# Down weights of the last expert group in column parts of 512, 256 and 256, its first partner scattered by halves, unused products moved

### What is the reference?

```python
# 256 tokens, D = 1024, 32 experts of width 256, two experts per token; all float32
h = h + token_mixer(rmsnorm(h, norm1_g), ...)          # attention, convolution and latent attention branches
hn = rmsnorm(h, norm2_g)
# route: best group of 4, then 2 of its 8 experts; e runs over the experts, rows over their tokens
y_e = (silu(x_e @ w_exp_gate[e]) * (x_e @ w_exp_up[e])) @ w_exp_down[e]
h = h + segment_sum(weight * y_e)
out = rmsnorm(h, final_g)                              # mean of squares over all 1024 columns
```

### What was edited?

The last group's four down matrices are loaded as columns 0 to 511 of all four, then columns 512 to 767 of all four, then columns 768 to 1023 of all four (12 transfers in place of 9). TensorE multiplies, scatters and lets ScalarE square each of these parts in turn, so the tail squares 256 columns per 128 tokens, and `early_sums` adds the earlier sums in four small ScalarE operations (two before). The first group's scatter is split in two halves around the product of the first 512 columns. The unused product behind the first group's down products is gone; one stands ahead of the last transposes and one behind them. The branch for overflowing experts is changed to match (left out here).

```diff
--- before.py
+++ after.py
@@ scratch columns @@
+        EARLY = MAXV[:, 2:4]
+        FIRST_HALF, NEXT_QUARTER, LAST_QUARTER = slice(0, 512), slice(512, 768), slice(768, D)
@@ SyncE: loads of the last group's four down matrices @@
-            def load_down_part(i, half, rows, signal):
-
-                cut = lambda ap: ap.rearrange("p (j d) -> p j d", j=2)[:, rows, half * 512:half * 512 + 512]
+            def load_down_part(i, columns, signal):
+
+                cut = lambda ap: ap.rearrange("p (j d) -> p j d", j=2)[:, :, columns]
                 sp.dma_start(cut(ring_slot(i % RING)), cut(e_down[expert[LOADS[i][0]]])).then_inc(signal, 16)
 
             for i in HALVED:
                 freed(i)
-                load_down_part(i, 0, slice(0, 2), s.last_first_half)
-            for i in HALVED[:-1]:
-                load_down_part(i, 1, slice(0, 2), exp_in[i % RING])
-            load_down_part(LAST - 1, 1, slice(0, 1), s.last_quarter)
-            load_down_part(LAST - 1, 1, slice(1, 2), exp_in[(LAST - 1) % RING])
+                load_down_part(i, FIRST_HALF, s.last_first_half)
+            for i in HALVED:
+                load_down_part(i, NEXT_QUARTER, s.last_third)
+            for i in HALVED:
+                load_down_part(i, LAST_QUARTER, exp_in[i % RING])
@@ ScalarE @@
-            act.wait_ge(s.half_added, 1)
-            square(0, 0, SS).then_inc(s.final_sq, 1)
+            def early_sums(signal, done):
+
+                for total, bias in ((SS, EPSV), (EARLY, None)):
+                    for t in range(TT):
+                        nc.scalar.activation(SUMV[:, t:t + 1], total[:, t:t + 1], ACT.Identity,
+                                             bias=SUMV[:, t:t + 1] if bias is None else bias, scale=1.0 / D).then_inc(signal, 1)
+                    done += TT
+                    act.wait_ge(signal, done)
+
+            for t in range(TT):
+                act.wait_ge(s.part_added, t + 1)
+                square(t, FIRST_HALF, SS[:, t:t + 1]).then_inc(s.final_sq, 1)
+            for t in range(TT):
+                act.wait_ge(s.part_added, TT + t + 1)
+                square(t, NEXT_QUARTER, EARLY[:, t:t + 1]).then_inc(s.final_sq, 1)
             act.wait_ge(s.y_ps, n * 4 + 4)
-            nc.scalar.activation(LAST_Y2[:, 0:T], STEP_Y[:, 0:T], ACT.Copy, scale=WS[:, 1:2]).then_inc(s.y_hi, 1)
-            act.wait_ge(s.half_added, 2)
-            square(1, 0, SS).then_inc(s.final_sq, 1)
+            nc.scalar.activation(LAST_Y2[:, T:2 * T], SPARE[:, 0:T], ACT.Copy, scale=WS[:, 1:2]).then_inc(s.y_hi, 1)
+            act.wait_ge(s.final_sq, 2 * TT)
+            early_sums(s.final_sq, 2 * TT)
...
-            act.wait_ge(s.final_sq, TT)
-            for t in range(TT):
-                nc.scalar.activation(SUMV[:, t:t + 1], SS[:, t:t + 1], ACT.Identity, bias=EPSV, scale=1.0 / D).then_inc(s.final_sq, 1)
+            act.wait_ge(s.final_sq, 4 * TT)
             for t in range(TT):
                 act.wait_ge(s.o_ps, count * 4 + (2 * GROUPS - 1 + t))
-                square(t, 1, MAXV).then_inc(s.final_sq, 1)
-                act.wait_ge(s.final_sq, 2 * TT + t + 1)
+                square(t, LAST_QUARTER, MAXV[:, t:t + 1]).then_inc(s.final_sq, 1)
+                act.wait_ge(s.final_sq, 4 * TT + t + 1)
@@ VectorE @@
             link(first_half(0))
             dve.wait_ge(s.last_ps, 1)
-            V.tensor_scalar(LAST_Y2[:, T:2 * T], SPARE[:, 0:T], WS[:, 1:2], None, ALU.mult).then_inc(s.y_split, 1)
+            V.tensor_scalar(LAST_Y2[:, 0:T], STEP_Y[:, 0:T], WS[:, 1:2], None, ALU.mult).then_inc(s.y_split, 1)
             dve.wait_ge(s.final_sq, 2)
             link(first_half(1))
@@ TensorE: last_step @@
                 hidden(n, 1)
+                pe.wait_ge(s.final_g_ready, 2)
+                keep_awake(1, 1)
                 hidden_t(n, 1)
-                pe.wait_ge(s.final_g_ready, 2)
+                keep_awake(1, 1)
                 down(n, 0, 0)
                 down(n, 0, 1)
 
                 pe.wait_ge(s.hidt_sb, n * 2 + 2)
-                keep_awake(0, 1)
+                scatter_half(n, 0, 0)
                 pe.wait_ge(s.last_first_half, 16 * len(HALVED))
-                last_product(HIDDEN[:, :], slice(0, 512), 0)
-                last_product(HIDDEN[:, :], slice(0, 512), 1).then_inc(s.y_ps, 1)
-                scatter(n, 0)
+                for j in range(2):
+                    ins = last_product(HIDDEN[:, :], FIRST_HALF, j)
+                ins.then_inc(s.y_ps, 1)
+                scatter_half(n, 0, 1)
                 pe.wait_ge(s.y_split, n * 4 + 3)
                 for t in range(TT):
                     lhs = SELT[:, 1, t * P:(t + 1) * P]
                     mm(ACC[2 * t][:, :], lhs, LAST_Y[:, 0, :], start=False, stop=False, skip_group_check=True)
-                    mm(ACC[2 * t][:, :], lhs, LAST_Y[:, 1, :], start=False, stop=True, skip_group_check=True).then_inc(s.half_added, 1)
-                for position, _, _ in tiles(n, 1)[:-1]:
+                    mm(ACC[2 * t][:, :], lhs, LAST_Y[:, 1, :], start=False, stop=True, skip_group_check=True).then_inc(s.part_added, 1)
+                pe.wait_ge(s.last_third, 16 * len(HALVED))
+                for j in range(2):
+                    ins = last_product(STEP_Y[:, 0:T], NEXT_QUARTER, j)
+                ins.then_inc(s.last_ps, 1)
+                pe.wait_ge(s.y_split, n * 4 + 4)
+                for t in range(TT):
+                    mm(ACC[2 * t + 1][:, 0:T], f32(SELT[:, 1, t * P:(t + 1) * P]), LAST_Y2[:, 0:T], start=False, stop=True,
+                       skip_group_check=True).then_inc(s.part_added, 1)
+                for position, _, _ in tiles(n, 1):
                     arrived(position, 2)
-                pe.wait_ge(s.last_quarter, 16)
-                last_product(STEP_Y[:, 0:T], slice(512, 768), 0)
-                last_product(SPARE[:, 0:T], slice(768, 1024), 0)
-                arrived(tiles(n, 1)[-1][0], 2)
-                last_product(STEP_Y[:, 0:T], slice(512, 768), 1).then_inc(s.y_ps, 1)
-                last_product(SPARE[:, 0:T], slice(768, 1024), 1).then_inc(s.last_ps, 1)
+                for j in range(2):
+                    ins = last_product(SPARE[:, 0:T], LAST_QUARTER, j)
+                ins.then_inc(s.y_ps, 1)
+                pe.wait_ge(s.y_hi, n * 4 + 4)
                 for t in range(TT):
-                    lhs = f32(SELT[:, 1, t * P:(t + 1) * P])
-                    pe.wait_ge(s.y_hi, n * 4 + 4)
-                    mm(ACC[2 * t + 1][:, 0:T], lhs, LAST_Y2[:, 0:T], start=False, stop=True, skip_group_check=True)
-                    pe.wait_ge(s.y_split, n * 4 + 4)
-                    mm(ACC[2 * t + 1][:, T:2 * T], lhs, LAST_Y2[:, T:2 * T], start=False, stop=True, skip_group_check=True)\
-                        .then_inc(s.o_ps, 1)
+                    pe.wait_ge(s.final_sq, TT + t + 1)
+                    mm(ACC[2 * t + 1][:, T:2 * T], f32(SELT[:, 1, t * P:(t + 1) * P]), LAST_Y2[:, T:2 * T], start=False, stop=True,
+                       skip_group_check=True).then_inc(s.o_ps, 1)
+            def scatter_part(n, pair, t, half):
+
+                after(pe, s.y_split, n * 4 + 2 * pair + half + 1)
+                lhs = SELT[:, pair, t * P:(t + 1) * P]
+                mm(ACC[2 * t + half][:, :], lhs, y_part(0, half), start=False, stop=False, skip_group_check=True)
+                ins = mm(ACC[2 * t + half][:, :], lhs, y_part(1, half), start=False, stop=True, skip_group_check=True)
+                if half:
+                    ins.then_inc(s.o_ps, 1)
+
+            def scatter_half(n, pair, half):
+
+                for t in range(TT):
+                    scatter_part(n, pair, t, half)
```

More of the change, by code:

```diff
@@ L158, in trunk_kernel @@
             wselt_ps selt_sb hid_ps half_hid_ps hid_t hid_ready hidt_ps hidt_sb y_ps y_hi y_split o_ps
-            last_first_half last_quarter last_ps half_added diagonal_ready final_g_ps final_g_ready final_sq final_root final_rstd first_half_out
+            last_first_half last_third last_ps part_added diagonal_ready final_g_ps final_g_ready final_sq final_root final_rstd first_half_out
             redone out_ready stored router_chain sel_part sel_chain step_chain x_chain acc_ready order_chain wsel_part
@@ L968, in _, with square @@
             nc.scalar.activation(LAST_Y[:, 0, :], HIDDEN[:, :], ACT.Copy, scale=WS[:, 1:2]).then_inc(s.y_hi, 1)
-            def square(t, half, total):
-                return nc.scalar.activation(SQUARES[2 * half + t], ACC[2 * t + half][:, :], ACT.Square, accum_out=total[:, t:t + 1])
-            act.wait_ge(s.half_added, 1)
-            square(0, 0, SS).then_inc(s.final_sq, 1)
+            def square(t, columns, total):
+                at = columns.start - columns.start // 512 * 512
+                part = ACC[2 * t + columns.start // 512][:, at:at + columns.stop - columns.start]
+                return nc.scalar.activation(SQUARES[2 * (columns.start // 512) + t][:, at:at + columns.stop - columns.start], part,
```

(37 more changed lines are left out.)

### Where does the old version spend its time?

How to read it: one execution, slowest core, us unless ns; L and a number is a source line. 1 busy time by engine, 2 the same in 40 slices (tenths; PEclk the granted TensorE clock), 3 DMA queues, 4 the chain that set the end, 5 groups by cost and what they waited for, 6 DMA issues and landing times.

```text
span 465.9 us, 7757 instructions
## 1 busy us (share of the span) xinstructions
PE 442.1 (95%) x3041; PEld 318.4 (68%) x3041; DVE 270.2 (58%) x528; ACT 187.0 (40%) x352; POOL 37.2 (8%) x32
## 2 busy tenths in 40 slices
PE   8999999999999999999999999999998999958884
PEld 6999899899999999998876354363443544614232
DVE  3759668999999987876466352512545514312023
ACT  6653557545654636564472032140130131311024
POOL 1010000213212331410000000000000000000000
PEclk9999999999999999999999999999998999989988
DMA  8992556878843458858579999999999999999992
GB/s 271 291 294 92 181 161 210 289 254 303 271 148 130 151 190 276 289 227 229 192 292 427 352 362 412 390 418 395 425 418 423 421 420 421 421 421 421 419 365 93
DMA packets 57143, 141.68 MB, mean 304 GB/s; under 512 B 8747, under 2 KB 40722, under 8 KB 45842
## 3 DMA queue, kind: packets, MB, share of 16 engines
q1 hardware_dynamic: 56818, 141.10, 80.8%
q10 hardware_dynamic: 288, 0.07, 0.1%
HBM read 140.11 MB, written 1.05 MB: 303 GB/s over the span
## 4 chain that ended last, share of the span: by engine, by line
PE 75%; SPq 9%; DMA 7%; DVE 5%; ACT 2%; issue 1%; ACTq 0%; DVEq 0%
PE bank L1679 12%; PE bank L1681 11%; PE bank L1680 11%; PE bank L2036 11%; SPq L533 8%; PE bank L2081 7%; DMA expert_slots<-in_w_exp_down 6%; PE bank L1656 2%; PE bank L1977 2%; PE bank L1910 2%; PE bank L1912 2%; PE bank L1911 2%; PE bank L2156 2%; PE bank L1978 1%; DMA expert_slots<-in_w_in 1%
## 5 line engine op out<-in xcount | busy, mean ns | idle before, releaser
L1679 PE MATMUL bank<-act_hi,w_parts 128*128 128x256 f32 x384 | 110.0, 286 | 0.9 <-DVE w_parts L1029 0.5
L1681 PE MATMUL bank<-act_lo,w_parts 128*128 128x256 f32 x384 | 107.8, 281 | 0.0
L1680 PE MATMUL bank<-act_hi,w_parts 128*128 128x256 f32 x384 | 107.7, 281 | 0.0
L1029 DVE TENSOR_TENSOR w_parts<-expert_slots,w_parts 128x1024 fp32r<-128x1024 f32 (+4 forms) x63 | 80.2, 1301 | 17.6 <-ACT w_parts L707 17.6
L2036 PE MATMUL bank<-expert_slots,merged_t 128*64 128x512 f32 (+1 forms) x304 | 80.2, 601 | 6.3 <-DMA part_words<-in_w_exp_up 4.9
L1679 PEld LDWEIGHTS bank<-act_hi,w_parts 128*128 128x128 f32 x384 | 72.7, 189 | 3.1 <-issue 1.6
L1680 PEld LDWEIGHTS bank<-act_hi,w_parts 128*128 128x128 f32 x384 | 72.4, 188 | 0.1
L1681 PEld LDWEIGHTS bank<-act_lo,w_parts 128*128 128x128 f32 x384 | 72.4, 189 | 0.0
L707 ACT ACTIVATE w_parts<-expert_slots 128x1024 fp32r<-128x1024 f32 (+4 forms) x63 | 62.0, 1021 | 25.1 <-issue 13.3
L2036 PE MATMUL bank<-scratch,merged_t 128*32 128x512 f32 (+1 forms) x112 | 51.3, 609 | 0.0
L2036 PEld LDWEIGHTS bank<-expert_slots,merged_t 128*64 128x64 f32 (+1 forms) x304 | 23.6, 125 | 39.2 <-issue 38.8
(11 more groups left out here) (314 smaller groups left out, 748.7 us busy)
## 6 DMA issues: line engine op xcount, KB each, us to landing
expert_slots<-in_w_exp_gate SPq DMA_DIRECT2D x18, 1024.0 KB, 12.6
expert_slots<-in_w_exp_up SPq DMA_DIRECT2D x18, 1024.0 KB, 15.1
expert_slots<-in_w_exp_down SPq DMA_DIRECT2D x18, 1024.0 KB, 20.7
expert_slots<-in_w_gate SPq DMA_DIRECT2D x16, 1024.0 KB, 5.9
expert_slots<-in_w_in SPq DMA_DIRECT2D x7, 1024.0 KB, 5.7
scratch<-in_w_exp_gate SPq DMA_DIRECT2D x7, 1024.0 KB, 22.6
scratch<-in_w_exp_up SPq DMA_DIRECT2D x7, 1024.0 KB, 24.7
part_words<-in_w_exp_gate SPq DMA_DIRECT2D x6, 1024.0 KB, 19.5
```

Of the source, the lines that this page charges most:

```text
L1029: ins = V.tensor_tensor(part_slice(WL, q, where), raw, f32(part_slice(WH, q, where)), ALU.subtract)
L1679: mm(dst, wh, xh, start=first, stop=False)
L1680: mm(dst, wl, xh, start=False, stop=False)
L1681: return mm(dst, wh, xl, start=False, stop=last)
```

### How fast was the old version?

| what | before |
|---|---|
| time, median of 3 (lowest to highest) | 468.53 us (468.5 to 469.57) |
| the profiled execution: its time, its span | 467.83 us, 465.9 us |
| TensorE busy, share of the span | 442.1 us, 95% |
| VectorE, ScalarE busy | 270.2 us, 187.0 us |
| mean DMA rate over the span | 304 GB/s |
| DMA rate at 418 to 436 us, loads of whole matrices (8 KB packets) | 421 GB/s |
| DMA rate at 446 to 447 us, loads of column halves (2 KB packets) | 387 GB/s |
| DMA rate near 30 us, loads of `w_in` (1 KB packets) | 344 to 352 GB/s |
| DMA rate at 453.2 to 453.8, 453.8 to 454.4, 454.4 to 455.6 us | 232, 137, 2 GB/s |
| unused product after the first group's down products | 449.80 to 450.86 us |

### Did it help?

About level: a run takes 0.37% more time than it did.

| | before | after |
|---|---|---|
| time, median of 20 runs each (lowest to highest) | 468.31 us (466.56 to 469.57) | 469.73 us (468.79 to 471.94) |
| ratio after to before, 95% interval | | 1.0037 (1.0027 to 1.0047) |
| profiled execution: time, span | 467.83 us, 465.9 us | 468.79 us, 467.0 us |
| start of the first group's down products | 444.46 us | 444.54 us |
| start of the product of the first 512 columns | 450.86 us | 449.89 us |

The kernel became slower by 0.37%, which is 1.7 us, the difference of the mean times; the medians lie 1.4 us apart. The profiled spans show 1.1 us of it; the profiled execution of the kernel after was the fastest of its 20. Up to the first group's down products the two profiles run alike (0.08 us apart), so the loss lies behind them.

What follows compares the result with a forecast made beforehand. From 444.5 us on, TensorE's order of work, not the stream, was taken to set the end. The terms -1.9 + 0.1 - 1.06 + 3.1 - 0.4 gave about -0.2 us, so 468.2 us, within 466.7 to 469.9 us.

Steps and rivals of the forecast that it cites:

- The clock would hold in the first group's down products: Two unused products fill TensorE's stretch before these products, keeping full clock: 3.45 us instead of 5.34, minus 1.9 us.
- The removed unused product: On TensorE, the unused product behind the first group's down products goes: minus 1.06 us.
- a late first part: The last group's first 2 MB may land near 449.3 us, making TensorE's product 0.3 us late.
- Waits between the parts: On TensorE up to the last product's end: split, VectorE wait, scatter and late landing add 3.1 us together.
- the split: Half the first scatter no longer covers the first part's high and low split (1.5 us): plus 0.6 us.
- VectorE, which first scales the first half: The scatter of columns 512 to 767 waits for VectorE's scaling: 1.3 us idle on TensorE.
- scatter ahead of the last product: The scatter of columns 512 to 767 comes before the last product instead of behind it: 0.9 us.
- The tail: After the last product, small sums hold ScalarE until about 459.0 us; narrower squares, 0.2 us each, give minus 0.4 us.
- The stream in 1 KB packets: The stream's 2 MB at 349 instead of 386 GB/s end 0.6 us later, near 455 us, ahead of their use.
- The way to slower that was named: Clock falls anyway, in the down products or after new gaps: plus 1.9 us, 470.1 us; slower by over 0.3%: chance 0.20.

### Why was the prediction wrong?

The forecast was 468.2 us, within 466.7 to 469.9, most likely no change; measured were 469.73 us and a ratio of 1.0037 (1.0027 to 1.0047), slower by some 1.7 us. The median lies inside the range, but the direction was missed: a sum of -0.2 us stood against a loss.

**The main cause.** The last 512 columns of the last down product, which the kernel before took as two products back to back, two copies side by side on ScalarE and VectorE and one round of scatters, are taken one 256-column part after the other. From the start of the product of the first 512 columns to the end of the span this takes 17.11 us where it took 15.04. Up to the product of columns 512 to 767 nothing is lost (4.65 us, before 4.81). From there to the end of the last product it takes 4.24 us where it took 1.48. With all of the change but its moved unused products the same stretch took 17.06 us and the ratio was 1.0049 (1.0027 to 1.0071); with only the unused products moved it took 15.13 us and the ratio was 0.9987 (0.9977 to 0.9998). The 2.0 us outweigh the 1.0 us won ahead of them. They go with the order and not with the loads as such: with the last product of the changed kernel moved ahead of the scatter of columns 512 to 767 the ratio fell to 1.0000 (0.9988 to 1.0013). With the last two parts handled together, but their loads still in 256 columns each, it was 1.0004 (0.9990 to 1.0018) and the stretch took 16.13 us. That gave back only 1.0 of the 2.0 us, because the two parts then waited 1.07 us for the last bytes, a wait that the three-part order hides.

**The clock would hold in the first group's down products, minus 1.9 us.** It did: granted 1.00 instead of 0.67, 3.64 us instead of 5.34, minus 1.7; the forecast had 3.45 us at full clock. The fall itself is less fixed than taken: it came in both profiles of the kernel before, and not in the one kernel that had the parts but the same pause, with TensorE busy for 0.51 of 2.80 us. The Trainium skill, "TensorE: Matmul & The Clock Gate", section "Part 1: The HAM clock gate (the "warmup" mystery)", says that the activity monitor runs free of the kernel, so that the same program meets it at another phase from run to run. These three profiles agree with that, and do not prove it.

**The removed unused product, minus 1.06 us, and a late first part, plus 0.3 us.** The unused product did go; the late first part was mis-sized. TensorE came to the first part's product after half a scatter and still waited 0.6 us for its data, which came 5.3 us behind the start of the first group's down products. With only the unused products moved that wait was 1.7 us. So 2.8 us saved on TensorE let the first part's product start only 1.0 us earlier. The prediction gave 449.3 us for the landing without a working, and it was 449.9. An estimate from its own numbers comes out right: 2 MB at the 386 GB/s of the profile take 5.4 us, counted from the arrival at 444.4 us.

**Waits between the parts, plus 3.1 us with that landing.** This is the step that failed: the prediction priced the cut into parts by its waits and left the pieces of work at their old size. The stretch between the end of the first group's down products and the end of the last product grew by 4.35 us, not 3.1 (10.64 us, against the 6.29 us that were left of the old one without the unused product). All terms that it named are in the trace: 0.5 us for the split (0.6 forecast), 1.0 us for VectorE, which first scales the first half (1.3 forecast), 1.1 us of scatter ahead of the last product (0.9 forecast), 0.6 us for the landing (0.3 forecast), together 3.2. What it put at nothing is the rest, 1.2 us. Two products of 256 columns apart take 1.10 and 1.04 us where both together took 1.48: plus 0.7 us. The pieces ahead of them (half a scatter, the product of the first 512 columns, half a scatter, the first part's scatter) take some 0.5 us longer apart than in one run. The prediction's own terms also add up to 457.4 us for the end of the last product and not to its 457.3; measured was 458.78.

**The tail, minus 0.4 us.** Right in size, minus 0.5: from the last product's end to the end of the span it takes 8.22 us, 8.75 before. Four small sums on ScalarE stand in front of the last square, as forecast; it starts at 460.45 us, 0.29 us behind the last of them. Narrower squares pay back a little.

**The stream in 1 KB packets, later but ahead of its use.** Right for this kernel: with the last 2 MB in 2 KB packets the ratio was again 1.0037. The stream did slow down, 351 against 388 GB/s, and with the last two parts handled together TensorE waited 1.07 us for it. The Trainium skill, "DMA: Bandwidth & Descriptors", section "Why small descriptors are slow (HBM only)", puts a fixed overhead of about 3 cycles on each packet. As an estimate from that page, by this overhead alone 1 KB packets would reach 96% of the rate of 2 KB packets. The trace shows 90%, and the measurement decides.

**The way to slower that was named** was a falling clock, plus 1.9 us. It was not the way taken: the granted clock is 1.00 from 444.5 us to the last product.

The sum of what the profiles show: minus 1.0 us up to the first part's product, plus 2.6 us from there to the end of the last product, minus 0.5 us behind it, plus 1.1 us in the span. The runs give 1.7 us by their means, 1.4 by their medians. The remaining 0.3 to 0.6 us stay open; single profiles can't show them. The changed kernel with its last product moved into the wait for VectorE has the same gap the other way: 0.65 us by the trace, 1.7 us by the runs.

### What carries over to other kernels?

Cutting the last stage into more parts in series can pay only where the engines would otherwise wait for data; here the last bytes were there some 2 us before their product, and the one added part cost 1.0 us of wait for VectorE, 1.1 us of scatter ahead of the last product and 0.7 us for two short products apart. Before speeding up an engine ahead of a stream, find when the next data land: 2.8 us saved on TensorE were worth 1.0 us, since the first part's product could not start before 5.3 us behind the previous arrival in any case. Put each unused or independent piece of work into a wait that the trace shows, as the last product was put into the wait for VectorE, and look at what then stands in a row on the next engine.

### What did the runs show of the hardware?

The same short pause on TensorE (busy for 0.50 to 0.54 us of 2.8 to 2.9 us) was followed by a granted clock of 0.50 for some 3 us in two profiles of one kernel and by no fall in a third profile, of a kernel that is the same on TensorE up to there. Nor did the clock fall (it stayed at 1.00) around an unbroken wait of 1.7 us, with only the unused products moved. So keeping TensorE busy through such a pause brings back 1.7 us of TensorE only in executions in which the clock would have fallen. Loads in 1 KB packets moved at 351 GB/s, in 2 KB packets at 388, in 8 KB packets at 421, all with the DMA engines shown as fully busy (shares of 1.10, 1.06 and 1.01), so that the busy share doesn't tell how fast they move bytes.
